# VectorE sums the sample's row for two more projections, and the end of the kernel is reordered

### Which function is being tuned?

```python
h = rmsnorm(x, g_norm[l])
a_u, a_v, a_z, b_q, b_k, b_v, b_gd, b_z, c_q, c_z, gl = split_proj(h, w_in[l])
...
out_b = gla_out(o, gn_g[l], b_z, x.dtype)          # rmsnorm(o) * silu(b_z)
...
proj = jnp.einsum('btic,icd->btid', br, w_branch)  # PA, PB, PC
x = x + jnp.sum(gates * proj, axis=-2) @ w_out
...
y_sample = rmsnorm(xs, g_final)
```

### Which lines change?

BZ and PB join `ROW_SUMMED`, with their sums in space that is free at the time. BZ's row is joined at CQ's third unit (number 2), PB's at AV's second. The merge of PB moves from PB's last unit to AV's third. PC's row is joined at PA's unit 4 and not at unit 1. At the end the sample's norm is taken between the two parts of the prompt's output, its row is scaled and stored then, and of the other two stores SyncE issues one and ScalarE the other.

```diff
-ROW_SUMMED = ("CZ", "AZ", "AU", "AV", "GC", "PC")
+ROW_SUMMED = ("BZ", "CZ", "AZ", "AU", "PB", "AV", "GC", "PC")
-JOINED = {("V", 1): "CZ", ("MK", 6): "AZ", ("PB", 7): "AU", ("GC", 7): "AV", ("GA", 0): "GC", ("PA", 1): "PC"}
+JOINED = {("CQ", 2): "BZ", ("V", 1): "CZ", ("MK", 6): "AZ", ("PB", 7): "AU", ("AV", 1): "PB", ("GC", 7): "AV", ("GA", 0): "GC",
+          ("PA", 4): "PC"}
...
-            sp.wait_ge(sem("y_ready"), 3)
+            sp.wait_ge(sem("row_scaled"), 1)
+            sp.dma_start(y_out[OWN:ROWS, :].rearrange("o (q c) -> (o q) c", c=QW), yrow[0:P:REP, HALF:WIDE]).then_inc(sem("y_stored"), 16)
+            sp.wait_ge(sem("y_ready"), 2)
             sp.dma_start(y_out[0:OWN, 0:HALF], yrow[0:OWN, 0:HALF]).then_inc(sem("y_stored"), 16)
-            sp.dma_start(y_out[0:OWN, HALF:D], yrow[OWN:P, 0:HALF]).then_inc(sem("y_stored"), 16)
-            sp.dma_start(y_out[OWN:ROWS, :].rearrange("o (q c) -> (o q) c", c=QW), yrow[0:P:REP, HALF:WIDE]).then_inc(sem("y_stored"), 16)
...
+                if name == "CQ" and n == 3:
+                    sample_out("BZ", sbz, ACT.Copy)
...
+                if n == 1:
+                    act.wait_ge(sem("row_squares"), 1)
+                    A(yinv[:, 1:2], ps[:, 7, 1:2], ACT.Sqrt, scale=1.0 / (REP * D), bias=eps).then_inc(sem("row_root"), 1)
...
+            act.wait_ge(sem("y_ready"), 2)
+            act.dma_start(y_out[0:OWN, HALF:D], yrow[OWN:P, 0:HALF]).then_inc(sem("y_stored"), 16)
...
+                    if part == 0:
+                        pe.wait_ge(sem("y_sq"), 1)
+                        MM(ps[:, 7, 1:2], ones[:, 0:P], yss[:, 1:2], start=True, stop=True, skip_group_check=True).then_inc(
+                            sem("row_squares"), 1)
...
+                    if name == "PB":
+                        dve.wait_ge(sem("branch_ready"), 1)
+                        dve.wait_ge(sem("v_spread"), 1)
...
             def scores_mask():
                 dve.wait_ge(sem("at_done"), 1)
+                dve.wait_ge(rows_joined, ROW_SUMMED.index("BZ") + 1)
...
-                if name in ("PB", "PA") and n == 7:
+                if name == "AV" and n == 2:
+                    dve.wait_ge(rows_joined, ROW_SUMMED.index("PB") + 1)
+                    branch_merge("PB")
+                if name == "PA" and n == 7:
                     branch_merge(name)
...
+                if n == 1:
+                    dve.wait_ge(sem("row_root"), 1)
+                    link(V.reciprocal(yinv[:, 1:2], yinv[:, 1:2]))
+                    dve.wait_ge(sem("y_weighted"), 1)
+                    dve.wait_ge(sem("y_sq"), 1)
+                    V.tensor_scalar(yrow[:, HALF:WIDE], gf[:, HALF:WIDE], yinv[:, 1:2], None, ALU.mult).then_inc(sem("row_scaled"), 1)
```

More of the change, by code:

```diff
@@ L200, in bass_rows_step @@
         late_sum, later_sum = ra[:, A_AT + 2 * QW:A_AT + 2 * QW + D], ra[:, A_KC + WIDE:A_KC + WIDE + D]
-        row_sum = {"CZ": mkv[:, 2 * KT * XW - D:2 * KT * XW], "AZ": late_sum, "AU": late_sum, "AV": later_sum, "GC": late_sum,
+        row_sum = {"BZ": ra[:, A_AT:A_AT + D], "PB": mkv[:, M_B + D + 2 * WIDE:M_B + D + 2 * WIDE + BH * BV], "CZ": mkv[:, 2 * KT * XW - D:2 * KT * XW], "AZ": late_sum, "AU": late_sum, "AV": later_sum, "GC": late_sum,
                    "PC": later_sum}
@@ L677, in _ @@
                 A(junk[:, cs], yrow[:, cs], ACT.Square, accum_out=yss[:, i:i + 1]).then_inc(sem("y_sq"), 1)
+                if n == 1:
+                    act.wait_ge(sem("row_squares"), 1)
+                    A(yinv[:, 1:2], ps[:, 7, 1:2], ACT.Sqrt, scale=1.0 / (REP * D), bias=eps).then_inc(sem("row_root"), 1)
             act.wait_ge(sem("y_summed"), 1)
-            A(yinv[:, 1:2], ps[:, 7, 1:2], ACT.Sqrt, scale=1.0 / (REP * D), bias=eps).then_inc(sem("y_root"), 1)
-            act.wait_ge(sem("y_summed"), 2)
             A(yinv[:, 0:1], ps[:, 6, 0:1], ACT.Sqrt, scale=1.0 / D, bias=eps).then_inc(sem("y_root"), 1)
@@ L1197, in _ @@
             output()
-            pe.wait_ge(sem("y_sq"), 1)
-            MM(ps[:, 7, 1:2], ones[:, 0:P], yss[:, 1:2], start=True, stop=True, skip_group_check=True).then_inc(sem("y_summed"), 1)
             for part in range(2):
@@ L1235, in row_add @@
                 x = xs[:, n, 0:1]
-                if name == "PC":
+                if name in MERGED:
                     place = HALF + (n % 2) * P + n // 2 * REP
-                    x = turned[:, 0, place:place + 1]
+                    x = turned[:, 0 if name == "PC" else 1, place:place + 1]
                 if n == 0:
@@ L1241, in row_add @@
                         dve.wait_ge(sem("branch_ready"), 2)
+                    if name == "PB":
+                        dve.wait_ge(sem("branch_ready"), 1)
+                        dve.wait_ge(sem("v_spread"), 1)
                     if name == "AV":
                         dve.wait_ge(sem("cs_done"), 1)
+                    if name == "BZ":
+                        dve.wait_ge(sem("xo_ready"), 8)
                     if name == "CZ":
-                        dve.wait_ge(sem("xo_ready"), 8)
                         dve.wait_ge(sem("gd_done"), 1)
@@ L1577, in _ @@
                 V.tensor_tensor(gf[:, cs], yrow[:, cs], gf[:, cs], ALU.mult).then_inc(sem("y_weighted"), 1)
-            dve.wait_ge(sem("y_root"), 2)
-            V.reciprocal(yinv, yinv).then_inc(sem("y_scale"), 1)
+                if n == 1:
[4 more added lines that the diff above has]
+                    V.tensor_scalar(yrow[:, HALF:WIDE], gf[:, HALF:WIDE], yinv[:, 1:2], None, ALU.mult).then_inc(sem("row_scaled"), 1)
+            dve.wait_ge(sem("y_root"), 1)
+            V.reciprocal(yinv[:, 0:1], yinv[:, 0:1]).then_inc(sem("y_scale"), 1)
             dve.wait_ge(sem("y_scale"), 1)
@@ L1582, in _ @@
             V.tensor_scalar(yrow[:, QW:HALF], gf[:, QW:HALF], yinv[:, 0:1], None, ALU.mult).then_inc(sem("y_ready"), 1)
-            V.tensor_scalar(yrow[:, HALF:WIDE], gf[:, HALF:WIDE], yinv[:, 1:2], None, ALU.mult).then_inc(sem("y_ready"), 1)
 def _moving(w):
```

### What does the profiler show before the change?

One profiled execution on the slowest core, in us unless ns is written; L12 is line 12 of the kernel. 1 busy time (PEld: TensorE's weight loads), 2 busy tenths in 40 slices (PEclk: granted clock), 3 DMA queues, 4 the chain that ended last, 5 costly groups with the idle time before them and its releaser, 6 DMA issues.

```text
span 291.8 us, 6444 instructions; the slowest of 8 cores (286.4 to 291.8 us)
## 1 busy us (share of the span) xinstructions
PE 276.7 (95%) x2835; PEld 167.4 (57%) x2835; DVE 157.7 (54%) x220; ACT 98.8 (34%) x158; POOL 35.6 (12%) x68
## 2 busy tenths in 40 slices
PE   7299999999899999999999999999999999969993
PEld 7299987443654456585685855466533344425551
DVE  1466812459544535659449450376189955884122
ACT  3459033886300037730524430640601060310312
POOL 1248003005200050102000000100071000000000
PEclk9879999999999999999999999999999999999886
DMA  6999999999999999999999999579999999999601
GB/s 131 286 335 315 251 335 300 252 352 325 340 281 340 336 335 321 320 343 255 299 294 344 309 339 272 179 205 314 339 320 294 363 342 318 336 344 326 222 2 37
DMA packets 20932, 84.26 MB, mean 289 GB/s; under 512 B 2413, under 2 KB 2421, under 8 KB 18472
## 3 DMA queue, kind: packets, MB, share of 16 engines
q1 hardware_dynamic: 18056, 73.70, 79.6%
q0 software_dynamic: 2848, 10.15, 11.7%
HBM read 82.72 MB, written 1.12 MB: 287 GB/s over the span
## 4 chain that ended last, share of the span: by engine, by line
PE 81%; DVE 9%; ACT 3%; DMA 3%; issue 2%; SPq 0%; DVEq 0%
PE ps L707 29%; PE ps L695 25%; PE ps L715 15%; PE ps L1050 6%; DVE ra L1255 3%; DMA raw<-in_w_K 3%; DVE ra L1315 2%; PE ps L989 1%; PE ps L1035 1%; DVE ra L1334 1%; ACT ra L474 1%; PE ps L966 1%; ACT ra L482 1%; PE ps L1069 1%; ACT L482 0%
## 5 line engine op out<-in xcount | busy, mean ns | idle before, releaser
L707 PE MATMUL ps<-raw,xo 128*32 128x512 f32 (+1 forms) x576 | 70.0, 572 | 0.0
L1225 DVE TENSOR_TENSOR w_lo<-raw,w_hi 128x1024 fp32r<-128x1024 f32 x20 | 24.2, 1220 | 26.0 <-ACT w_hi L442 26.0
L1255 DVE SCALAR_TENSOR_TENSOR ra<-raw,xs,ra 128x1024 f32<-128x1024 f32 x28 | 35.9, 1282 | 1.7
L707 PE MATMUL ps<-raw,turned 128*32 128x256 f32 (+1 forms) x384 | 33.1, 472 | 0.0
L715 PE MATMUL ps<-raw,xs 128*32 128x256 f32 (+1 forms) x384 | 28.6, 361 | 0.0
L707 PEld LDWEIGHTS ps<-raw,xo 128*32 128x32 f32 x576 | 16.8, 109 | 20.1 <-issue 14.8
L442 ACT ACTIVATE w_hi<-raw 128x1024 fp32r<-128x1024 f32 x20 | 20.4, 1057 | 18.6 <-DMA raw<-in_w_MK 7.5
L695 PE MATMUL ps<-xg_lo,w_hi 128*128 128x258 f32 x64 | 19.6, 306 | 5.8 <-DVE w_lo L1225 5.8
L715 PEld LDWEIGHTS ps<-raw,xs 128*32 128x32 f32 x384 | 13.0, 110 | 20.1 <-issue 18.5
L707 PEld LDWEIGHTS ps<-raw,turned 128*32 128x32 f32 x384 | 12.8, 115 | 13.8 <-issue 6.9
L1050 PE MATMUL ps<-ra 128*128 128x320 f32 x64 | 18.8, 442 | 0.8 <-DVE ra L1356 0.8
(11 more groups left out here) (280 smaller groups left out, 427.8 us busy)
## 6 DMA issues: line engine op xcount, KB each, us to landing
raw<-in_w_BZ SPq DMA_DIRECT2D x4, 1024.0 KB, 32.3
raw<-in_w_CQ SPq DMA_DIRECT2D x4, 1024.0 KB, 15.9
raw<-in_w_CZ SPq DMA_DIRECT2D x4, 1024.0 KB, 16.4
raw<-in_w_V SPq DMA_DIRECT2D x4, 1024.0 KB, 25.9
raw<-in_w_GB SPq DMA_DIRECT2D x4, 1024.0 KB, 10.1
raw<-in_w_AZ SPq DMA_DIRECT2D x4, 1024.0 KB, 9.0
raw<-in_w_MK SPq DMA_DIRECT2D x4, 1024.0 KB, 9.2
raw<-in_w_MV SPq DMA_DIRECT2D x4, 1024.0 KB, 12.7
```

Source lines behind the costliest of these rows:

```text
L707: ins = MM(ps[r0:r0 + REP, b, cols], left[half][:, part * REP:(part + 1) * REP], right[half], start=start, stop=stop, skip_group_check=True)
L1225: V.tensor_tensor(w_lo[:, n % UNIT_SLOTS, :], src, f32(w_hi[:, n % UNIT_SLOTS, :]), ALU.subtract).then_inc(lo_done, 1)
L1255: V.scalar_tensor_tensor(out=sums, in0=w, scalar=x, in1=sums, op0=ALU.mult, op1=ALU.add).then_inc(row_summed, 1)
```

### What were the times without the change?

| what | value |
|---|---|
| two timed runs | 292.47 and 315.98 us (median 304.23) |
| profiled execution | 293.6 us; its span on the slowest core 291.8 us |
| TensorE (PE) busy | 276.7 us, 95% of the span |
| VectorE (DVE) / ScalarE (ACT) busy | 157.7 us (54%) / 98.8 us (34%) |
| granted TensorE clock, mean of a core | 0.971 to 0.992 |
| DMA | 84.26 MB, mean 289 GB/s |
| chain that ended last | PE 81%, DVE 9%, ACT 3%, DMA 3% |

### Did it help?

The kernel now needs 9.0% more time.

| | kernel before | changed kernel |
|---|---|---|
| median of the timed executions | 293.71 us (10) | 319.28 us (11) |
| range | 292.47 to 316.53 us | 318.33 to 324.57 us |
| ratio, changed to before | | 1.090, 95% interval 1.087 to 1.093 |
| mean granted clock of the cores in the profiled execution | 0.971 to 0.992 | 0.843 to 0.883 |
| busy, slowest core: TensorE / VectorE | 276.7 / 157.7 us | 303.5 / 176.4 us |

The change makes the kernel 9% slower. TensorE has fewer matmuls (2723 instead of 2835) and is busy for 27 us longer: its matmuls themselves take longer. Executions of either kernel in which one die is held at a lower clock than the other are left out of the ratio, but in the changed kernel nearly every core of both dies is held so, and that is what the ratio shows.

A forecast was written before the change was run, and what follows sets the result against it. The prediction took TensorE (95% busy) to bound the kernel outside a few handovers; its terms 4.7 - 2.2 - 2.3 - 1.2 = -1.0 us gave 292 us, no change, range 288 to 296.5.

The forecast's parts named there:

- BZ, +4.7 us: At the scores: VectorE's adds make them start about 4.7 us later, and TensorE's freed 3.0 us become idle time.
- the strongest way to the other side: After some 8 us idle at the scores the clock falls to 0.7-0.8, late slots hold up weights: about 299 us, chance 0.08.
- PB, -2.2 us: At PB's row, where TensorE leads: 3.0 us freed, some 0.8 us lost on MV's later weights and earlier arrival.
- PC's join, -2.3 us: At the join of PC's row: three more units of 0.86 us ahead cover TensorE's wait of 2.33 us, saving 2.3 us.
- The end, -1.2 us: At the kernel's last stores: one store goes ahead of time and two engines share the rest, saving 1.2 us.

### Why was the prediction wrong?

I forecast 292 us (288 to 296.5) and "no change"; the kernel takes 319 us, 9% more. The forecast was a sum of four terms: the sample's row of the projection BZ summed on VectorE (+4.7 us), the same for the projection PB (-2.2), the join of PC's row moved to a later unit (-2.3), and the new order at the end (-1.2). A "join" is the group of matmuls with ones that adds up the partitions of such a row; the "scores" are the first matmuls of the attention, right behind the projection CQ, which follows BZ.

**The main cause.** BZ's row sum on VectorE makes TensorE run at a granted clock of 0.81 for some 160 us on nearly every core. In the changed kernel core 0 is at 0.81 from 79 to 242 us and does 1228 matmuls in 163 us where the kernel before does 1518. With BZ's row put back and all else of the change kept, the ratio to the kernel before is 0.992; with nothing but BZ's eight adds (and the weights held for them) added to the kernel before, it is 1.097. Each of the two was measured on one chip. The order of time agrees: 22 of 24 traced cores of the changed kernel fall between 76 and 81 us, and the next part of the change, PB's first add, comes at 198 us. Two things in BZ's part bring the fall, and each can do so alone: the adds beside a busy TensorE (58 of 64 cores against 4 of 88 of the kernel before, the fall at 61 us with no idle time ahead) and the idle stretch of TensorE with the return from it (with such a stretch alone 44 of 56 cores against 26 of 88 on one chip, but 4 of 32 against 12 of 104 on another). The changed kernel has both, and in its first measurement 100 of 112 cores had the long stretch. Neither forces it: with BZ alone moved, two of five executions took 301 us with no such core. Which of the two set it off in the changed kernel isn't settled. Of its 24 traced cores 22 are still at 1.00 while the adds run beside a busy TensorE, from 49 us to the idle stretch, and fall 1 to 5 us after the clock came back from that stretch, which points to the return. But with that idle stretch filled with matmuls 34 of 64 and 16 of 40 cores still had the long stretch, against 26 of 88 and 12 of 104 of the kernel before on the same chips. The last two cores fell at 20 us, before anything of the change had acted.

**BZ, +4.7 us.** The prediction said that TensorE would meet VectorE's delay at the scores, and that they start 4.7 us later. It was sized too small. On core 0 the scores start at 80.50 and not at 72.51 us, 8 us later; with BZ alone moved, in executions with the clock at 1.00 behind the join, the kernel took 301 us against 292.4 to 296.1, some 6 us. The step that failed is the place of the wait. The join of BZ's row stands in CQ's unit 2, and it needs the eighth add, which ends at 71.8 us; five units of CQ (5 x 1.29 = 6.5 us) come only after it. 71.8 + 0.4 + 6.5 = 78.7; the join and the first unit at the clock of 0.50 (1.4 us) and the last at 0.81 (0.4 us) give the rest. I counted VectorE's delay and didn't follow the semaphore from the last add to the unit that waits for it. VectorE's own part is smaller: with the adds alone and no join, the scores start at 76.0 us in the mean of the eight cores and at 72.9 before, 3.1 us later; with BZ alone moved, and so with the join, at 80.4.

**The clock.** The step that failed is the one that treated it as a side risk. I had the idle stretch and the fall of the clock as "the strongest way to the other side", with 299 us and a chance of 0.08. The fall to 0.50 is there and costs little (68 to 74 us, most of it idle anyway). It is the fall that the page of before has early on: its digits 8 and 7 are slices with 0.50 and 1.00 in them, 0.50 from 12 to 18 us on core 7 behind a wait of 5.8 us. The expensive one is the second fall, to 0.81, which the trace of before shows in none of its first 250 us, on no core; it shows it only near the end, on cores 6 and 7 from 272 to 288 us (the last digits 8, 8, 6 of the page's clock line). Its price, though, stood in the table of times: the second timed run of before took 315.98 us, and in later executions of that kernel at 315 to 318 us the slow cores have a mean clock of 0.88 to 0.89. That VectorE's work can lower TensorE's clock was in none of my terms.

**PB, -2.2 us.** Right, and a little more. With BZ put back, the stretch from the scores to the attention over the memory's values is 133.9 us on core 0 (74.82 to 208.75) and was 137.0 us before (72.51 to 209.48): 3.0 us shorter, as on six other cores (on one 2.1), and 2.6 us after PB's own join of 0.43 us. The wait for the low parts of the weights came, at 0.34 us; I had allowed 0.8 us with the earlier arrival.

**PC's join, -2.3 us.** The mechanism was right and the sum was not: the wait of 2.33 us went, but with BZ put back TensorE waits for the weights of PA, the projection in which the join stands: 3.2 us on core 0, 1.9 to 4.2 us on the eight cores, and nothing before. A gain ahead of a stage that the DMA queue feeds just in time is given back there; the DMA share of 0.9 and more stood in the page.

**The end, -1.2 us.** Sized too large. From the start of the last scaling to the end of the span it was 4.1 us before (285.80 to 289.9, core 0) and is 3.6 us now (311.34 to 314.9): 0.5 us. The issue of the last store did come 1.3 us earlier (0.54 us after the scaling starts, where it was 1.87), but that store needs 3.0 us from its issue to the end of the span, where it was 2.2 us.

PB, PC and the end together gave 0.8% (ratio 0.992), and not the 5.7 us that I had summed.

### What carries over to other kernels?

Before you move work to an engine that has time, find the instruction that waits for its last result and count what still comes behind it; the delay is paid there, not where the engine was last seen late. When one of two timed runs is some 20 us longer than the other, look at the granted clock of every core before you predict: a change can make the rare execution the usual one. In a kernel like this, with all engines loaded on eight cores, take a trial of the added work alone (here eight adds that nobody reads) before the rewrite. Where matmuls all take longer by one factor, as from 79 to 242 us here, the schedule isn't the cause, and busy shares and waits won't show it.

### What did the runs show of the hardware?

- A third value of the granted clock, 0.81. In most traces it stays for some 160 us: 79 to 242 us in the changed kernel, 61 to 222 us with the adds only (with a spell at 0.50 inside, after a wait at the scores), 82 to 243 us with the idle stretch, 73 to 233 us with it filled. It then goes back to 1.00 under the same dense work. It can be longer or shorter: cores 2 and 3 of the first trace of the changed kernel had it from 20 to 247 us (with spells at 0.50), cores 6 and 7 of the kernel before from 272 to 288 us.
- It comes to cores in neighbouring pairs: in every execution on record both cores of a pair (0 and 1, 2 and 3, 4 and 5, 6 and 7) have the long stretch or neither has. With the adds only, cores 4 and 5 of the profiled execution had spans of 297.0 and 290.0 us at 0.960 and 0.992, the other six 314.3 to 317.7 us.
- How often it comes depends on the chip: the kernel before had it on 4 of 88 cores on one, 12 of 104 and 26 of 88 on two others.
- What sets it off inside the chip was not measured. That it is current, as the Trainium skill says ("TensorE: Matmul & The Clock Gate", part 1), would fit both triggers, adds beside matmuls and eight cores coming back to work at one time, but no run here shows it.
